# A weight stream whose next block is issued only when the block two places ahead has landed

### What is the reference?

```python
D_MODEL, SEQ, DEPTH = 1024, 512, 1
def reference(x, ...):
    h = x
    xn = rms_norm(h, norm1_w)
    proj = xn @ w_in + b_in
    u, v, q, k, vg, r, g_lr, gate_a, gate_b = jnp.split(proj, split_points, axis=-1)
    ya = chunked_sgu(gelu(u), gelu(v), sgu_ln_w, sgu_ln_b, sgu_w, sgu_b)
    gk = log_sigmoid(g_lr @ w_gk2 + b_gk) / 16
    yb = gla(q, k, vg, gk, r, gla_norm_w)          # gated linear attention, 4 heads
    merged = sigmoid(gate_a) * (ya @ w_branch_a) + sigmoid(gate_b) * (yb @ w_branch_b)
    h = h + merged @ w_out
    xn2 = rms_norm(h, norm2_w)
    h = h + (silu(xn2 @ w_ffn_gate) * (xn2 @ w_ffn_up)) @ w_ffn_down   # inner width 2816
    return rms_norm(h, final_norm_w)
```

### What does the change do?

Ahead of the issue of every block from the third on, SyncE also waits for the landing of the block two places earlier in ORDER, with the helper that TensorE uses. The last block's pieces count on semaphores of their own and no later block waits for them. Order, slots and bytes are as before.

```diff
@@ -256,6 +256,8 @@
                 slot, before = RING[b]
                 if before is not None:
                     sp.wait_ge(block_used, before + 1)
+                if b >= 2:
+                    arrived(sp, *ORDER[b - 2])
                 dst = raw[slot]
                 if name[0] == "k":
                     sp.dma_start(dst[:, 0:BLK // 2], kstream[int(name[1])]).then_inc(landed[slot], 16)
```

### Where does the old version spend its time?

One profiled execution on the slowest core, in us unless ns is written; L12 is line 12 of the kernel. 1 busy time (PEld: TensorE's weight loads), 2 busy tenths in 40 slices (PEclk: granted clock), 3 DMA queues, 4 the chain that ended last, 5 costly groups with the idle time before them and its releaser, 6 DMA issues.

```text
span 253.5 us, 3419 instructions; the slowest of 8 cores (250.4 to 253.5 us)
## 1 busy us (share of the span) xinstructions
PE 219.7 (87%) x1502; PEld 136.0 (54%) x1502; DVE 49.8 (20%) x107; ACT 53.3 (21%) x87; POOL 13.9 (5%) x28
## 2 busy tenths in 40 slices
PE   0589999999999999999998959889999966867582
PEld 0583443446567446666886646556666444634351
DVE  0275240548504010602011021020100200000002
ACT  2088100773600325110110130011101010003002
POOL 8300070001000000000000000000000000000000
PEclk9999999999999999999999999999999997999997
DMA  5999999999999999999999999999999999999911
GB/s 88 288 358 324 345 339 335 330 336 344 336 340 333 327 340 337 310 350 333 349 328 346 333 343 317 335 344 340 337 337 330 345 333 345 339 331 344 298 77 41
DMA packets 12343, 79.78 MB, mean 315 GB/s; under 512 B 1503, under 2 KB 1787, under 8 KB 3368
## 3 DMA queue, kind: packets, MB, share of 16 engines
q1 hardware_dynamic: 11832, 78.79, 93.3%
q0 software_dynamic: 352, 0.63, 0.9%
q10 hardware_dynamic: 144, 0.13, 0.1%
HBM read 79.29 MB, written 0.26 MB: 314 GB/s over the span
## 4 chain that ended last, share of the span: by engine, by line
PE 63%; DMA 29%; ACT 2%; issue 1%; DVE 1%; SPq 1%; DVEq 0%; ACTq 0%
PE acc L668 26%; DMA raw<-wstream 25%; PE acc L729 11%; PE acc L832 6%; PE acc L784 5%; DMA xt<-x_t 5%; PE acc L857 3%; PE acc L707 2%; PE acc L771 1%; PE acc L752 1%; PE acc L681 1%; SPq L266 1%; PE acc L722 1%; PE acc L809 1%; PE acc L714 1%
## 5 line engine op out<-in xcount | busy, mean ns | idle before, releaser
L668 PE MATMUL acc<-raw,hw 128*64 128x256 f32 x320 | 36.7, 387 | 3.5 <-DMA raw<-wstream 3.5
L668 PE MATMUL acc<-raw,xn_own 128*64 128x256 f32 x288 | 33.9, 383 | 0.0
L668 PEld LDWEIGHTS acc<-raw,hw 128*64 128x64 f32 x320 | 22.7, 138 | 16.6 <-DMA raw<-wstream 5.5
L729 PE MATMUL acc<-xt,raw 128*128 128x512 f32 x64 | 28.2, 595 | 0.0
L668 PE MATMUL acc<-raw,act_t 128*64 128x256 f32 x160 | 19.5, 385 | 8.4 <-DMA raw<-wstream 8.4
L668 PEld LDWEIGHTS acc<-raw,xn_own 128*64 128x64 f32 x288 | 19.6, 137 | 11.4 <-issue 1.7
L729 PEld LDWEIGHTS acc<-xt,raw 128*128 128x128 f32 x64 | 12.0, 190 | 15.2 <-issue 14.3
L668 PEld LDWEIGHTS acc<-raw,act_t 128*64 128x64 f32 x160 | 11.0, 136 | 16.5 <-DMA raw<-wstream 9.7
L707 PE MATMUL acc<-ident,xt 128*128 128x128 f32 x32 | 7.5, 426 | 9.9 <-DMA ident<-ident_d 8.9
L784 PE MATMUL acc<-raw,xt 128*128 128x512 f32 x32 | 14.3, 594 | 0.0
L832 PE MATMUL acc<-sc_scaled,xr 128*128 128x256 f32 x64 | 14.1, 381 | 0.0
(11 more groups left out here) (201 smaller groups left out, 198.9 us busy)
## 6 DMA issues: line engine op xcount, KB each, us to landing
raw<-wstream SPq DMA_DIRECT2D x70, 1024.0 KB, 25.0
xt<-x_t SPq DMA_DIRECT2D x4, 512.0 KB, 9.6
raw<-kstream SPq DMA_DIRECT2D x4, 512.0 KB, 16.0
raw<-wstream SPq DMA_DIRECT2D x1, 512.0 KB, 31.4
raw<-wstream SPq DMA_DIRECT2D x2, 256.0 KB, 27.7
swt<-sgu_wt POOLq DMA_DIRECT2D x1, 256.0 KB, 10.2
mask_f<-score_mask POOLq DMA_DIRECT2D x1, 128.0 KB, 9.5
out<-y ACTq DMA_DIRECT2D x1, 128.0 KB, 2.6
```

What stands on the lines that cost most here:

```text
L668: mm = pe.matmul(dst[h * T:(h + 1) * T, :], lhs(k), w[:, k, h * DV:(h + 1) * DV], start=(first and k == 0), stop=(last and k == 3), skip_g ...
L729: mm = pe.matmul(bank[B_K[hd]], w[:, k, :], xt[:, k, :], start=(k == 0), stop=(k == KD - 1))
```

### How long did it take before?

| | before |
|---|---|
| time, median of 3 runs | 253.17 us (252.76 to 253.91) |
| span of the profiled execution, slowest core | 253.5 us (the eight: 250.4 to 253.5) |
| PE busy | 219.7 us, 87% |
| DVE, ACT, POOL busy | 49.8, 53.3, 13.9 us |
| DMA moved | 79.78 MB, mean 315 GB/s |
| SyncE's DMA queue (q1) | 78.79 MB, 93.3% of 16 engines' span |
| granted TensorE clock, both dies | 0.989 and 0.990 of full |

### What happened to the run time?

Slower: a run takes 11.1% more time than it did.

The changed kernel takes 280.91 us (279.07 to 282.51, five runs) against 253.14 us in the same comparison: a ratio of 1.1105, with a 95% interval of 1.1051 to 1.1158. It is 28 us slower. Some executions of any kernel fall in a slower state, with the clock of one die lower; ratios leave them out, times in us are medians of all executions.

A forecast was written before the change was run, and what follows sets the result against it. The prediction took weight bytes over bandwidth to bound the kernel: 253.2 us, minus 2 for engines ending together, plus 1 at the start, so about 252.0 us, range 249.5 to 259.0.

The forecast's parts named there:

- the weight stream sets the end: Whole kernel: weight bytes over bandwidth set the end; a 1 MB block takes about 3.1 us at 336 GB/s.
- the slot waits would vanish behind the new wait: SyncE's issues: slots come free well before a two-deep queue needs them, since the shortest flight was 13.3 us.
- TensorE is not the limit late in the kernel: From 177.92 us: the chain is two weight-block flights, 29.79 and 32.42 us, with a few us of TensorE behind each.
- The step that failed: Steady flow: an issue has one block, 3.1 us, to cover 2.9 us, an estimate that just fits.
- The 2.9 us of a small store: Every issue: time from issue to landing, taken from a small store as what queued blocks must cover.
- The rival named in the prediction: Steady flow: engines idle 0.1 us in each of some 70 blocks, about 259 us; chance of slower 0.38.
- The gain of 2 us: End of stream: engines held within two blocks should end together, worth about 2 us.
- The tail with DMA shares of 0.54 to 0.07: After about 241 us: a few engines finish some 3 us after the mean.
- The cost at the start: Start: four half-size key blocks, 1.5 us each, no longer cover the 2.9 us to landing; costs about 1 us.
- Small gaps can be caught up: Steady flow: 384 GB/s at 12 to 14 us says the stream can make up small gaps.

### Why was the prediction wrong?

**The main cause.** The weight stream sets the end of the kernel, and with two 1 MB blocks in flight it no longer runs at full rate: 291 to 307 GB/s in steady stretches against 334 to 339 before, 3.46 us per block against 3.16. The number of blocks in flight shows it: one 405.1 us, two 280.9, three 256.5, four 254.6. With the slots alone as the limit the kernel took 253.1 us in the comparison with two in flight and 255.3 us in that with one, three and four. Three in flight, with the same wait on all sixteen engines before each block, gave a ratio of 1.0039 to the kernel before; two gave 1.1105.

**What bounds the kernel.** The prediction said that the weight stream sets the end, as bytes over bandwidth, that the slot waits would vanish behind the new wait, and that TensorE is not the limit late in the kernel. The last two held, and the stream still sets the end, but no longer at the bandwidth that it had. SyncE's waits for TensorE's main weight matmuls (L668 before, L670 after) fell from 87.9 to 1.3 us, and the last block of the stream landed 23.0 us later in a span that grew by 23.8 us.

**The step that failed** was the judgement that in steady flow one block, 3.1 us, just covers the 2.9 us from issue to landing of a small store. That took each block as one thing that ends at one moment. A block ends on sixteen engines at sixteen moments: in the changed kernel the first and the last are 1.3 to 1.6 us apart. When the last engine releases the next issue, the engine that is furthest ahead has, by estimate, about 3.1 - 1.5 = 1.6 us of the remaining block left, and with one block in flight steady bytes came about 1.9 us after the landing that released them. So some engines run dry at each block. The packets show them: on average 5.5 of the sixteen engines start anew at each block of the changed kernel, against 0.5 in the kernel before and 0.6 with three in flight.

Two things can make an engine run dry here, its lead over the slowest engine and a late start of the next block, and both are in the traces. With one in flight a flight took 4.9 us, which would allow 2.45 us per block with two if nothing was uneven; a fixed time of that size is therefore not enough by itself to explain 3.46 us. But the fixed time is also longer at full rate: the engines that had run dry started a median of 2.1 us after the issue (the middle half 1.6 to 2.4), against 1.2 us with one in flight (12.5 engines per block found in the same way) and 1.5 us for the latest five of these. The 2.9 us of a small store told neither this growth nor the spread. How the 0.30 us per block divides between the two is not shown: no run removed one of them alone.

The Trainium skill, page "DMA: Bandwidth & Descriptors", section "Anatomy of one DMA — SWDGE (gpsimd) path", gives a transfer's time as a fixed 2.0 us plus its bytes at 436 GB/s; by that a 1 MB block alone is estimated at 4.4 us. The measured flight alone, issued from SyncE, was 4.9 us, so the trace agrees to half a us. The same page, section "Latency and other measured facts", has memory latency rise to 2 us at high load. The later starts at full rate, 2.1 us against 1.5 for the latest five engines with one block in flight, agree with it in direction; that memory is why is shown by no run here.

**The rival named in the prediction**, engines that idle at each block because the first bytes of the next issue come too late, was this mechanism with the wrong size. It counted 0.1 us for each block and 259 us; the loss was 0.30 us for each block, three times that, and the range ended at 259.0. Its 0.1 us had no row behind it.

**The gain of 2 us** that the prediction counted for engines that end together did not come. With three in flight from the eleventh block on, the spread of a block's landings shrank from 5.4 to 7.4 us to 2.5 to 2.9 us, and the ratio was 0.9985 (0.9950 to 1.0019). The tail with DMA shares of 0.54 to 0.07 was read as lost time of the mean engine; aligning the engines was worth 0.5% at most.

**The cost at the start** was mis-sized: 1 us was counted. In the changed kernel the 11th block landed 2.9 us later than before, and the stream fell to 39 GB/s at 16 to 18 us; the waits on the third to the tenth block alone cost 2.34%, 6 us. With these waits left out and the later ones kept, the ratio was still 1.1036 against 1.1105, so beside the steady loss the start adds less than it costs alone. That half-size blocks cover only half as long fits the hole, but no run changed their size.

**"Small gaps can be caught up"**, from a window of 384 GB/s, was wrong as well. With the waits on the third to the tenth block alone, the 11th block landed 5.1 us late and the 74th still 6.0 us late, against a kernel on the same chip whose start was unpaced. One short window above the mean is not spare rate.

**TensorE's clock** was not the cause. In the changed kernel's slowest core the granted clock was 0.81 of full at 180 to 210 us, where it was 1.00 before. But with three blocks in flight it was 0.81 there too, and the time was within 0.4% of the kernel before. The changed kernel's own cores say the same: four had a mean clock of 0.90 to 0.91 and took 271.1 to 277.3 us, the other four 0.97 to 0.99 and took 272.4 to 276.8 us.

### What carries over to other kernels?

When a transfer stream sets the end, this case says that a limit on what is in flight must leave enough queued on every DMA engine at the moment of the issue: the time from a landing to the next bytes at full rate plus the spread of the engines, not the mean time of one block. Here one 1 MB block left in the queue was too little (11% slower), two were nearly enough (0.4%) and three were enough. A comparison of 2.9 with 3.1 us is no margin: when a flow rests on so close a fit, count the other side as the likelier one.

### What did the runs show of the hardware?

- One block alone in flight moved at a mean of 437 GB/s over its three fullest half us (492, 377 and 442) and landed 4.9 us after its issue, while the full stream holds 334 to 339 GB/s. Such a rate does not last once the stream is full: with the waits at the start alone, it moved 342 GB/s at 60 to 90 us, and the hole was not made up.
- The time from an issue to an engine's first bytes depends on the load: a median of 1.2 us with one block in flight (1.5 us for the latest five engines of each block), 2.1 us with two for the 5.5 engines that had run dry.
- In the full stream the sixteen engines of a core raise the semaphore of one block over 5.4 to 7.4 us, about two blocks' worth. A run paced only in its first ten blocks kept a median spread of 1.8 to 3.0 us over the blocks behind them, with nothing holding it, and took 3.12 us per block for it, against 3.11 us with three in flight on the same chip.
- In the changed kernel's slowest core the granted clock was 1.00 until about 155 us and mostly 0.81 from there on. TensorE was busy for 26.43 of the 30 us at 120 to 150 us, and it stayed at 0.81 with only 22.23 of 30 us busy at 180 to 210 us. The kernel before was as busy at 120 to 150 us, 26.48 of 30, and kept 1.00 at 180 to 210 us with 26.93 of 30. The runs do not say why.
